# A hybrid decoder layer on one core: two squares one attention step later, identity products ahead of both transposes of x, and the scaling of x ahead of the first modulation tile

**Profile.** How to read it: one execution, slowest core, us unless ns; L and a number is a source line. 1 busy time by engine, 2 the same in 40 slices (tenths; PEclk the granted TensorE clock), 3 DMA queues, 4 the chain that set the end, 5 groups by cost and what they waited for, 6 DMA issues and landing times.

```text
span 1733.4 us, 25780 instructions
## 1 busy us (share of the span) xinstructions
PE 1688.3 (97%) x8004; PEld 1401.3 (81%) x8004; DVE 1224.0 (71%) x3012; ACT 703.0 (41%) x1049; POOL 897.8 (52%) x710
## 2 busy tenths in 40 slices
PE   7999999989999999999999999999999999999998
PEld 6777798878888888878788788888888888888886
DVE  7878677446897887768778322212888888888886
ACT  5444465553334444434344344323433333333333
POOL 0232202223320577657667776764676776777730
PEclk9999899999999999999999999999999999999999
DMA  9832195123236444435444344448999999999994
GB/s 354 312 141 74 49 398 222 71 101 121 81 119 238 146 146 146 146 117 168 135 146 146 109 146 135 146 138 297 326 367 365 361 372 375 344 392 350 377 354 152
DMA packets 149363, 376.21 MB, mean 217 GB/s; under 512 B 32048, under 2 KB 64944, under 8 KB 146096
## 3 DMA queue, kind: packets, MB, share of 16 engines
q1 hardware_dynamic: 114480, 308.04, 50.0%
q0 software_dynamic: 34816, 67.41, 10.9%
HBM read 312.25 MB, written 63.11 MB: 217 GB/s over the span
## 4 chain that ended last, share of the span: by engine, by line
PE 89%; DVE 5%; ACT 2%; issue 2%; DMA 1%; DVEq 1%; SPq 0%; ACTq 0%
PE bank L1127 16%; PE bank L1128 16%; PE bank L1129 16%; PE bank L1562 10%; PE bank L1566 10%; PE bank L1564 10%; PE bank L1348 1%; PE bank L1335 1%; PE bank L1522 1%; DMA g_in<-gate_scratch 1%; DVE modr L1634 1%; PE bank L1227 1%; DVE small L1766 1%; PE bank L1218 0%; DVE qkvT L1704 0%
## 5 line engine op out<-in xcount | busy, mean ns | idle before, releaser
L672 POOL DMA_INDIRECT gate_scratch<-merged,idx_cell x384 | 427.9, 1114 | 254.1 <-ACT aout L1043 135.9
L1127 PE MATMUL bank<-act_hi,whi 128*128 128x512 f32 x1312 | 516.0, 393 | 4.4 <-issue 2.8
L1129 PE MATMUL bank<-act_hi,wlo 128*128 128x512 f32 x1312 | 512.3, 390 | 4.0 <-issue 4.0
L1128 PE MATMUL bank<-act_lo,whi 128*128 128x512 f32 x1312 | 512.7, 391 | 1.7 <-issue 1.5
L2037 DVE TENSOR_TENSOR wlo<-raw,whi 128x1024 fp32r<-128x1024 f32 x252 | 307.9, 1222 | 252.8 <-ACT whi L1037 202.5
L1562 PE MATMUL bank<-whi,chi 128*128 128x512 f32 x768 | 298.8, 389 | 0.5 <-DVE clo L2186 0.5
L1564 PE MATMUL bank<-wlo,chi 128*128 128x512 f32 x768 | 298.8, 389 | 0.0
L1566 PE MATMUL bank<-whi,clo 128*128 128x512 f32 x768 | 298.8, 389 | 0.0
L1127 PEld LDWEIGHTS bank<-act_hi,whi 128*128 128x128 f32 x1312 | 247.5, 189 | 59.3 <-issue 6.6
L1129 PEld LDWEIGHTS bank<-act_hi,wlo 128*128 128x128 f32 x1312 | 247.3, 189 | 55.7 <-issue 4.0
L1128 PEld LDWEIGHTS bank<-act_lo,whi 128*128 128x128 f32 x1312 | 247.3, 189 | 53.4 <-issue 3.7
(11 more groups left out here) (364 smaller groups left out, 1836.9 us busy)
## 6 DMA issues: line engine op xcount, KB each, us to landing
raw<-in_expert_tiles SPq DMA_DIRECT2D x256, 512.0 KB
act_scratch<-aout SPq DMA_DIRECT2D x128, 256.0 KB
gate_scratch<-zeros SPq DMA_DIRECT2D x24, 1024.0 KB, 21.9
a_in<-act_scratch SPq DMA_DIRECT2D x128, 192.0 KB
g_in<-gate_scratch SPq DMA_DIRECT2D x128, 192.0 KB
modr<-in_mod_tiles SPq DMA_DIRECT2D x28, 512.0 KB
raw<-in_in_tiles SPq DMA_DIRECT2D x28, 512.0 KB
raw<-in_query_tiles SPq DMA_DIRECT2D x16, 512.0 KB
```

The source lines that it names most:

```text
L672: g.indirect_dma_start(out=gate_cells, out_offset=bass.IndirectOffsetOnAxis(ap=idx_cell[:, b, k:k + 1], axis=0), in_=merged[:, b, k:k + 1] ...
L1127: mm(out_bank[:], whi[:, slot, w], act_hi[:, k, :], start=(k == 0), stop=False)
L1128: mm(out_bank[:], whi[:, slot, w], act_lo[:, k, :], start=False, stop=False)
L1129: last = mm(out_bank[:], wlo[:, slot, w], act_hi[:, k, :], start=False, stop=(k == KD - 1))
```

**Old kernel.**

| what | before |
|---|---|
| median of 3 runs | 1721.3 us (1718.0 to 1726.28) |
| profiled execution, its own time / its span | 1735.6 us / 1733.4 us |
| PE busy, DVE, ACT, POOL | 97%, 71%, 41%, 52% |
| mean granted clock of TensorE | 0.993 |
| chain that ended last, by engine | PE 89%, DVE 5%, ACT 2% |
| granted clock, 9 to 70 us | 1.00 in each stretch |
| granted clock, 175 to 180, 180 to 185, 185 to 190, 190 to 195 us | 1.00, 0.68, 0.50, 0.79 |
| granted clock, 210 to 225 us | 1.00 |
| granted clock, 374 to 378, 378 to 381, 381 to 385, 385 to 390 us | 1.00, 0.80, 0.50, 0.84 |

**Computes.**

```python
mod = silu(c) @ w_mod + b_mod                     # shift, scale, gate, twice
h = rms_norm(x, pre_mix_gain) * (1 + scale_m) + shift_m
proj = h @ w_in                                   # attention k, q, v; GDN q, k, v; z; b, a
oa = diff_attention(qa, ka, va, lam)              # 4 heads x 4 blocks of queries
qkv = silu(causal_depthwise_conv(proj_gdn, conv_w))
qg, kg = l2_norm(q part of qkv), l2_norm(k part)  # sums of squares over a head
og = gated_delta_rule_chunked(qg, kg, vg, g, beta)
y = concat(rms_norm(oa), rms_norm(og) * silu(z)) @ w_out
x = x + gate_m * rms_norm(y, post_mix_gain)
h = rms_norm(x, pre_ffn_gain) * (1 + scale_f) + shift_f
x = x + gate_f * rms_norm(peer_ffn(h), post_ffn_gain)   # 16384 experts, 8 heads, top 16
```

**Patch.** It does four things. The number of identity products ahead of the first transposes rises from 10 to 16. Twenty identity products are put between the output projection and the transposes of x1. The squares of GDN tiles move from ACT steps 10 and 14 to the ends of steps 11 and 15, behind that step's exponentials and copy; the silu stays. On DVE the inverse root and the scaling of two blocks of x come ahead of the first modulation tile instead of behind it.

```diff
-WARM = 10
+WARM = 16
+WARM_QUERY = 20
@@ ACT
                     if g == 0:
                         act.wait_ge(s_modu, 40)
+                if s in (11, 15):
+                    g = (s - 11) // 4
+                    c0 = GDN_ORDER[4 * g]
                     act.wait_ge(s_silu, g + 1)
                     for n in range(c0, c0 + 4):
                         sc.activation(l2r[:, n, :], qkvT[:, n, :], ACT.Square).then_inc(s_sq, 1)
@@ TensorE, behind the output projection
+            pe.wait_ge(s_x1[0], 1)
+            pe.wait_ge(s_yq, 1)
+            for _ in range(WARM_QUERY):
+                mm(bank[0][:, 0:P], ident[:], ident[:], start=True, stop=True)
             pe.wait_ge(s_xs, NB)
             pe.wait_ge(s_xs1, 1)
             for k in range(KD):
@@ DVE, at the start
             dve.wait_ge(s_c, 16 * 3)
+            dve.wait_ge(s_rt, 1)
+            v.reciprocal(rstd, rstd).then_inc(s_rst, 1)
+            v.drain()
+            for b in range(2, NB):
+                last = ts(xn[:, b, :], xn[:, b, :], rstd[:, b:b + 1], None, ALU.mult)
+            last.then_inc(s_xsd, 1)
             for q in range(4):
                 for m in range(4 * q, 4 * q + 4):
                     mod_tile(m)
-                    if m == 0:
-                        dve.wait_ge(s_rt, 1)
-                        v.reciprocal(rstd, rstd).then_inc(s_rst, 1)
-                        v.drain()
-                        for b in range(2, NB):
-                            last = ts(xn[:, b, :], xn[:, b, :], rstd[:, b:b + 1], None, ALU.mult)
-                        last.then_inc(s_xsd, 1)
```

**Estimate beforehand.** The prediction took TensorE as the bound (busy 97% of the span, 89% of the chain), with gains only where it waits or is slowed: 0.8 + 1.2 + 2.5 + 1.0 = 5.5 us, giving 1715.8 us, range 1709 to 1722.

**Effect.** The edit hardly moved the run time (+0.47%).

The change made the kernel slower by about half a per cent: 1729.34 us (median of 12 runs, 1726.5 to 1734.34) against 1721.28 us (12 runs, 1717.59 to 1726.28). The ratio is 1.0047, with a 95% interval of 1.0037 to 1.0058; the medians are 8.1 us apart.

The account below looks back on a forecast made before the run.

Parts of the forecast that it names:

- That wait goes.: At the squares: TensorE's 1.18 us wait for VectorE's difference, behind 2.19 us of ACT work, disappears; counted as 1.2 us.
- Half of the lost clock of the first sums: Over 180 to 195 us: the lowered clock costs about 5 us, of which half, 2.5 us, is regained.
- At the start: First transposes: earlier scaling of x and six more products end them some 3 us earlier; 0.8 us reaches the end.
- Ahead of the transposes of x1: In TensorE's 6.03 us pause: twenty products (4.6 us) fit, transposes run about twice as fast; about 1.0 us remains.
- The strongest way to the other side: Identity products at 0.46 us each: twenty outlast their pause by 3.2 us, clock still falls at the sums; about 1725 us.

**Why the prediction was wrong.**

The prediction was 1715.8 us, with a range of 1709 to 1722, from gains of 0.8 us at the start, 3.7 at the squares and 1.0 at the transposes of x1; the kernel took 1729.34 us. It gave a chance of 0.71 to a change within 0.5%. The ratio of 1.0047 lies in that band, but on the slower side; that the band came out is luck. The main cause of the loss is that without the squares ahead of it (2.19 us on ACT) the rounding of the weight tile came earlier and let GpSimd's subtraction start earlier, and VectorE's negation of the attention maxima then stood still beside it. The negation of 128x2 went from 0.17 us to 2.32 us in step 11 and 3.70 us in step 15; everything behind it on VectorE, ACT and TensorE came late. From the first sums of squares to the k by k products TensorE took 55.0 us where it had taken 48.4, 6.6 us more, where the medians differ by 8.1. With the rounding of the weight tile put behind the squares, which delays GpSimd and leaves the squares where the change put them, both negations took 0.17 us and the kernel 1721.25 us: a ratio to the kernel before of 1.0008 (0.9993 to 1.0023) where the change has 1.0047 (1.0037 to 1.0058).

The Trainium skill, page "SBUF — State Buffer", section "Who interferes with whom", says that VectorE and GpSimd share a pair of ports to the memory, that a tensor_scalar can contend for it in its two-port modes, and that whoever starts first keeps the other out for the whole instruction. The traces agree: the negation, started 0.10 us behind the subtraction, ended 0.02 us behind its end (176.57 and 176.55 us). In which mode the negation ran no trace shows.

Point by point:

- **"That wait goes."** This is the step that failed. It said that TensorE's wait of 1.18 us for VectorE's difference in step 11 falls away because ACT no longer has 2.19 us of squares ahead of the exponentials. ACT was indeed free earlier, but the path now ran over VectorE. The negated maxima came at 176.57 us, ACT waited 1.24 us for them, and the exponentials ended at 178.1 us; the convolution that stands behind the negation on VectorE moved with it and ended at 179.7 us, the difference came only then, and TensorE's wait became 1.6 us. With GpSimd delayed TensorE did not wait there at all, so the step failed at the negation beside GpSimd, which the prediction left out.
- **The second group of squares was not given a term at all.** It was put at nothing without a reason, and most of the loss lies here. In step 15 GpSimd's fill of the zeros buffer followed the subtraction at once, and the negation ended only with the fill (with the fill moved behind the squares alone it took 1.96 us for 3.70). It held the exponentials to 217.89 us, the squares behind them ended at 221.86, and TensorE, ready at 219.2 us, waited 2.71 us. The sums then ran partly at 1.2 GHz, 5.06 us for 3.63 in the traces where TensorE had not waited. From the first sums to the k by k products the changed kernel lost 6.6 us (its distance to the kernel before grew from 1.3 to 7.9 us). With only this second group put back in step 14, TensorE took 48.8 us for the stretch and not 55.0. With both groups back in their old steps the kernel took 1723.98 us, a ratio of 1.0023 (1.0010 to 1.0037).
- **Half of the lost clock of the first sums, 2.5 us, was counted as a gain.** It did not come: by the chain the row of one-column products took 5.95 us again, partly at 1.2 GHz. By the timeline it took 6.10 us in the kernel before and in the changed one. With GpSimd delayed and no wait ahead of the row, it took 4.63 us, so the clock fell even then. That this is less can't be put down to the missing wait: behind waits of 1.2 to 1.6 us the row took 4.86 to 5.22 us in the other five traces, and 5.22 of these in a kernel whose program up to there is that of the kernel before.
- **At the start, 0.8 us of gain was counted.** Mechanism and direction were right up to the shift on ACT: the transposes ended 3.6 us earlier and the shift came at 19.45 us for 20.01. What was missed is the price of ending early: TensorE then idled 4.42 us, the clock fell, and the first tile ended 0.9 us later. With the start alone changed the kernel took 1723.06 us, a ratio of 1.0008 (0.9996 to 1.0020), so the start lies between a gain of 0.7 us and a loss of 3.4 us, with a loss of 2.1 us by the medians.
- **Ahead of the transposes of x1, 1.0 us was counted.** The products fitted in the pause and the transposes ran 1.7 times as fast, both as said. The gain was swallowed behind them: VectorE's subtraction waited for GpSimd's two subtractions, and the next shift stood 6.40 us behind the scaling, before 6.47. This is read from the rows; no run took GpSimd away there. With the twenty products alone the kernel took 1721.46 us, a ratio of 1.0004 (0.9993 to 1.0016).
- **The strongest way to the other side** was given as products that outlast their pause, 1725 us. They did not: those of x1 ended 1.56 us ahead of the transposes, those at the start 0.36 us. The side was possible, the way was another.

What stays open: how the 3 us that are left with both groups of squares back (1723.98 us) divide into the start (2.1 us by the medians when it is changed alone) and chance; the intervals overlap.

**What to carry to other kernels.**

Before work is moved on one engine, look at what now starts earlier on the others, and at whether that runs beside a short instruction which others wait for. A tiny operation on VectorE whose duration varies, from 0.17 to 2.12 us in the kernel before and to 3.70 us in the changed one, is the mark of such a collision, and it can be read from the timeline ahead of a change: in the kernel before the negation took 0.17 us only where GpSimd was idle or started later, in 3 of 16 steps, and 0.95 to 2.12 us in the others. The change put both of its steps among the others. A wait that is shortened by making an engine ready earlier is worth nothing unless the next thing that it needs is ready too; an earlier end of the transposes even bought a longer pause and a slower clock.

**What the runs showed of the hardware.**

- A negation of 128x2 beside two GpSimd instructions that followed each other at once was done only when both were: 3.70 us through the rest of a subtraction and a fill; with the fill moved away it took 1.96 us. VectorE's next instruction is on record from the end of the subtraction (216.03 us) and ends with the fill too (1.83 us for 0.74), so what the negation still lacked at that moment is not shown.
- The PEclk column read 1.00 while TensorE ran at half pace at the very start: ten identity products took 4.61 us there, and twenty took 4.63 us at 376 us in the kernel with the products of x1 alone. Until the first change of the clock is on record, the spacing of the products tells more than the column.
- In all eight traces the clock fell while TensorE was in the first sums (products of one column), whether or not it had waited ahead of them: it read 0.50 to 0.55 from 185 to 190 us.
- The fall at 220 to 225 us comes and goes between executions: the clock was 1.00 there in the kernel before and 0.66 in the kernel with the products of x1 alone, whose program up to that point is the same. That is worth 5 x 0.34 = 1.7 us, so the start of a single stage in one trace is no better known than that. Over the longer stretch it evened out: from the first sums to the k by k products both took 48.38 us, the four other kernels in which TensorE did not wait for the second squares 48.7 to 48.8, the one with the fill moved 51.6 and the changed kernel 55.0.
